# A fp32 gated conv and attention trunk on eight cores: v, k and four q tiles in one pass over the row tiles, row norms from squares of the turned x

## The chip, the cores and the metric

The kernel runs on the 8 cores of one Trainium2 chip. Every core runs the same program on its own 256 of the 2048 rows (and 64 rows ahead of them), and the cores exchange nothing. The metric is the device time of the slowest core in microseconds (us), the median of several executions. Engines: TensorE (PE: matmuls), VectorE (DVE), ScalarE (ACT), GpSimd (POOL) and SyncE (SP), which issues nearly all transfers.

## The reference, cut to what is computed

```python
h    = rms_norm(x, norm_pre)                    # x: 2048 rows of 1024, float32
proj = einsum('bsd,de->bse', h, w_in)           # w_in: 1024 x 8448
xa, b, c, za, q, k, v, zb, ga, gb = split(proj) # k, v: 128 columns, the others 1024
y_a  = (b * causal_conv3(c * xa) * silu(za)) @ w_proj_a
y_b  = (attention_with_sinks(q, k, v) * silu(zb)) @ w_proj_b   # chunks of 64, window of 128
m    = sigmoid(ga) * y_a + sigmoid(gb) * y_b
out  = x + rms_norm(m @ w_out, norm_post)
```

## The kernel before

**Numbers.** Every fp32 operand of a projection is split in two, a rounded high part and the rest. ACT writes the high part (`h_hi`, `w_hi`) by a copy, DVE the low part (`h_lo`, `w_lo`) by a subtraction that reads the high one. Each product is then three matmuls: high by high, and the two mixed ones (`three`, line 368). The factor `rstd` of the first norm is left out of `h` and put in later, when a projection leaves its bank, so the projections can begin before the norm is known.

**Tiles.** The turned x of a core lies as KT = 8 row tiles of 128 features by TH = 320 tokens (64 of them belong to the core before). A job is one output tile of 128 channels over all eight row tiles. The jobs in order: 0 is v, 1 is k (both over 320 tokens), 2 to 5 are q0 to q3, 6 to 9 are zb0 to zb3, 10 to 13 are xa0 to xa3 (all over 258 tokens), then c, za, b, the second halves, and the four token-major projections. Jobs {0,1}, {2,3,4,5} and {6,7} run side by side, row tile by row tile (`SIDE_BY_SIDE`, `channel_jobs`).

**Loads.** SP issues five head parts into `stage` (x and the v and k columns of `w_in` for row tiles 0, 1, 2-3, 4-5, 6-7: `HEAD_PARTS`, line 344), then three pieces (a piece is 128 x 1024 floats, 0.52 MB; four pieces are the 512 columns of one chunk), then the core's own rows `x_own` and the 64 rows `x_halo` (lines 348, 349), and then the other pieces. A piece goes to one of RAW = 5 raw slots, which is free when DVE has made the low part of the piece five before it. The high and low parts have RING = 8 slots; a piece's high part waits until the jobs that use the piece eight before it are done (`split_hi`).

**The norm.** `x_norm` (line 624) squares the three blocks of `x_own` and `x_halo` on ACT with a sum along the row. DVE adds eps (`x_mean`, line 853), POOL takes the power (line 1051), and PE spreads the result over the partitions (`norm_spread`, lines 479 and 484) inside jobs 2 to 5, after row tile 5 (`NORM_AFTER`). ACT copies it to `rstd`, and only then can DVE take v and k out of banks 0 and 1, the banks of jobs 6 and 7 (q needs no norm there: its scale is applied in the softmax).

**What sets the order.** All orders are written by hand: in each engine's loop over the jobs, `HI_BESIDE`, `LO_BESIDE`, `DRAINED_BESIDE` and `SPLIT_BESIDE` say which piece is split and which bank is drained at which job. Every engine works its list strictly in order; semaphores join them.

## Time and profile before

| what | value |
|---|---|
| time, median of 3 runs (lowest to highest) | 290.87 us (289.88 to 290.88) |
| profiled execution, time | 291.28 us |
| its span, slowest core (core 3) | 289.5 us |
| spans of the eight cores | 285.8 to 289.5 us |
| PE busy on core 3 | 277.6 us (96%) |
| DVE, ACT, POOL busy | 194.0, 165.8, 3.1 us |
| HBM read, written | 50.35 MB, 1.05 MB |

The profile shows the slowest core unless a row names another. Times count from that core's first instruction. In a row of the timeline the first number is the start, the second the duration, and the bracket holds the idle time of the engine before it and what ended it. Matmuls overlap in a pipeline, so the step from one start to the next is what a matmul costs, not its duration.

### The profile page before, as it was taken

The numbers are of one execution on the slowest core, as the hardware profiler recorded it, in microseconds if no ns is written. First come the engines' busy times: TensorE is split into PE (matmuls) and PEld (weight loads), VectorE is DVE, ScalarE is ACT, GpSimd is POOL, SyncE is SP. The second block draws the span as 40 slices with busy tenths as digits, with TensorE's granted clock in tenths as the row PEclk, the third lists the DMA queues.
The fourth block names the chain that finished last, engine by engine and source line by source line (L and its number), as shares of the span: only waits on it lengthen the run. The fifth ranks groups of instructions, "written<-read, shape, count | busy, mean of one in ns | idle before, by whom it ended". The sixth has DMA issues, their size and how long they took to land.

```text
span 289.5 us, 5483 instructions; the slowest of 8 cores (285.8 to 289.5 us)
## 1 busy us (share of the span) xinstructions
PE 277.6 (96%) x1866; PEld 258.0 (89%) x1866; DVE 194.0 (67%) x274; ACT 165.8 (57%) x297; POOL 3.1 (1%) x12
## 2 busy tenths in 40 slices
PE   7697999999999999999999999999999999999992
PEld 7687999999999999999999988888888888888891
DVE  2642988869968867878787666594883574479142
ACT  4636967367556628739646779659753615526020
POOL 1001000000000000000000000000000000000000
PEclk9799999999999999999999999999999999999998
DMA  6998679957726652564845442655655538523021
GB/s 172 304 299 307 184 250 186 322 163 204 221 84 208 196 178 87 207 200 102 275 155 147 147 145 74 217 168 185 231 203 162 208 126 305 162 75 144 1 75 72
DMA packets 14651, 51.76 MB, mean 179 GB/s; under 512 B 1760, under 2 KB 1760, under 8 KB 14624
## 3 DMA queue, kind: packets, MB, share of 16 engines
q1 hardware_dynamic: 14480, 51.39, 56.2%
q8 instruction: 16, 0.26, 0.4%
q14 instruction: 11, 0.09, 0.1%
q10 hardware_dynamic: 144, 0.02, 0.0%
HBM read 50.35 MB, written 1.05 MB: 178 GB/s over the span
## 4 chain that ended last, share of the span: by engine, by line
PE 88%; DMA 6%; SPq 2%; ACT 1%; issue 0%; DVE 0%; POOL 0%; DVEq 0%; POOLq 0%; ACTq 0%
PE bank L368 84%; DMA x_rows<-x_own 6%; PE bank L434 1%; PE bank L446 1%; SPq L341 1%; SPq L344 1%; PE bank L471 1%; ACT gates L624 0%; ACT gate_b L624 0%; POOL x_rstd L1051 0%; PE bank L479 0%; DVE x_rows L1033 0%; SPq L348 0%; DVEq L333 0%; POOLq L333 0%
## 5 line engine op out<-in xcount | busy, mean ns | idle before, releaser
L766 DVE TENSOR_TENSOR w_lo<-w_raw,w_hi 128x1024 fp32r<-128x1024 f32 x88 | 105.7, 1220 | 32.4 <-ACT w_hi L572 32.2
L368 PE MATMUL bank<-h_hi,w_hi 128*128 128x258 f32 (+1 forms) x400 | 114.7, 287 | 2.7 <-DVE w_lo L761 2.2
L368 PE MATMUL bank<-h_lo,w_hi 128*128 128x258 f32 (+1 forms) x400 | 113.9, 285 | 0.0
L368 PE MATMUL bank<-h_hi,w_lo 128*128 128x258 f32 (+1 forms) x400 | 113.7, 284 | 0.0
L572 ACT ACTIVATE w_hi<-w_raw 128x1024 fp32r<-128x1024 f32 x88 | 88.6, 1050 | 16.8 <-PE bank L368 8.8
L368 PEld LDWEIGHTS bank<-h_hi,w_hi 128*128 128x128 f32 x400 | 76.0, 190 | 3.1 <-issue 3.1
L368 PEld LDWEIGHTS bank<-h_lo,w_hi 128*128 128x128 f32 x400 | 76.0, 190 | 0.0
L368 PEld LDWEIGHTS bank<-h_hi,w_lo 128*128 128x128 f32 x400 | 76.0, 190 | 0.0
L368 PE MATMUL bank<-w_hi,ua_hi 128*128 128x512 f32 (+1 forms) x72 | 26.7, 371 | 0.0
L368 PE MATMUL bank<-w_hi,ua_lo 128*128 128x512 f32 (+1 forms) x72 | 26.4, 366 | 0.0
L368 PE MATMUL bank<-w_lo,ua_hi 128*128 128x512 f32 (+1 forms) x72 | 26.3, 366 | 0.0
L586 ACT ACTIVATE probs<-probs,negm,q_scale 128x128 f32<-128x128 f32 x32 | 15.4, 484 | 17.3 <-DVE negm L788 17.3
L368 PE MATMUL bank<-w_hi,h_hi 128*128 128x512 f32 x64 | 25.1, 392 | 0.0
L368 PE MATMUL bank<-w_lo,h_hi 128*128 128x512 f32 x64 | 25.0, 390 | 0.0
L368 PE MATMUL bank<-w_hi,h_lo 128*128 128x512 f32 x64 | 25.0, 390 | 0.0
L368 PEld LDWEIGHTS bank<-w_hi,ua_hi 128*128 128x128 f32 x72 | 13.6, 189 | 2.3 <-issue 0.3
L368 PEld LDWEIGHTS bank<-w_hi,ua_lo 128*128 128x128 f32 x72 | 13.6, 189 | 2.3
L368 PEld LDWEIGHTS bank<-w_lo,ua_hi 128*128 128x128 f32 x72 | 13.6, 189 | 2.1
L368 PEld LDWEIGHTS bank<-w_hi,h_lo 128*128 128x128 f32 x64 | 12.0, 188 | 2.5
L368 PEld LDWEIGHTS bank<-w_hi,h_hi 128*128 128x128 f32 x64 | 12.0, 188 | 2.3
L368 PEld LDWEIGHTS bank<-w_lo,h_hi 128*128 128x128 f32 x64 | 12.0, 188 | 2.3
L674 ACT ACTIVATE gates<-bank,half_rstd 128x512 f32<-128x512 f32 x8 | 5.5, 681 | 13.7 <-PE bank L368 13.7
(103 smaller groups left out, 286.6 us busy)
## 6 DMA issues: line engine op xcount, KB each, us to landing
w_raw<-pieces SPq DMA_DIRECT2D x88, 512.0 KB, 4.6
stage<-head SPq DMA_DIRECT2D x3, 576.0 KB, 8.5
x_rows<-x_own SPq DMA_DIRECT2D x2, 512.0 KB, 17.4
out<-x_rows SPq DMA_DIRECT2D x4, 256.0 KB, 2.1
stage<-norm_post SPq DMA_DIRECT2D x1, 512.0 KB, 9.2
stage<-head SPq DMA_DIRECT2D x1, 292.0 KB, 3.2
stage<-head SPq DMA_DIRECT2D x1, 288.0 KB, 3.5
gates<-x_halo SPq DMA_DIRECT2D x1, 256.0 KB, 18.7
```

The costliest lines, as they stand in the source:

```text
L341: sp.dma_start(w_raw[:, p % RAW, :], pieces[p]).then_inc(raw_loaded[p % RAW], 16)
L344: sp.dma_start(stage[:, HEAD_AT[n]:HEAD_AT[n + 1]], head[n]).then_inc(head_loaded[n], 16)
L368: mm = nc.tensor.matmul(dst, s, v, start=first and n == 0, stop=last and n == 2)
L434: mm = nc.tensor.matmul(scores_banks[:, c // 2, c % 2, :, :], queries[:, s % 4, c, :], keys[:, s % GROUPS, :, c * CHUNK:(c + 2) * CHUNK], ...
L446: mm = nc.tensor.transpose(bank[:, TURN_BANK, c * P:(c + 1) * P], probs[:, s % 2, c, :], ident[:, :])
L471: mm = nc.tensor.transpose(bank[:, TURN_BANK + n % 2, k * P:(k + 1) * P], merged[:, t, at:at + P], ident[:, :])
L572: A.activation(w_hi[:, p % RING, :], w_raw[:, p % RAW, :], ACT.Copy).then_inc(whi_ready, 1)
L586: A.activation(probs[:, s % 2, c, :], probs[:, s % 2, c, :], ACT.Exp, bias=negm[:, c:c + 1], scale=q_scale[:, c:c + 1], accum_out=esum[:, ...
L674: A.activation(tanh_wide[:, t, :], job_bank(j), ACT.Tanh, scale=half_rstd[:, t:t + 1]).then_inc(frees(j), 1)
L766: V.tensor_tensor(w_lo[:, p % RING, :], w_raw[:, p % RAW, :], f(w_hi[:, p % RING, :]), ALU.subtract).then_inc(wlo_ready, 1)
```

## The change

The head of the program is rebuilt.

- **One pass for six jobs.** `head_jobs` runs v, k and q0 to q3 side by side: for each row tile it issues all high by high products, then all with `h_lo`, then all with `w_lo`, each group behind its own waits. The head transfers carry the v, k and q columns (768) with each row tile of x: 0.30 MB (tile 0 with v, k), 0.26 MB (its q columns), then 0.56 MB for each of the tiles 1 to 7. ACT and DVE split tile by tile (`head_hi`, `head_lo`; tiles 0 and 1 in two steps). The next chunk is zb, which is piece 6 to 9.
- **Norm.** `x_own` and `x_halo` are no longer read for it. ACT squares each turned row tile (`x_squares`, 128 x 320), DVE adds the eight squares in four additions (`sum_squares`), PE sums over the partitions with three small matmuls (`row_means`) after jobs 6 and 7, DVE scales (`x_mean`, now two instructions, the first entry of job 6), POOL takes the power as before, and `norm_spread` comes after job 8.
- **Rows late.** `x_own` is loaded behind pieces 28 and 36, since it is now used only for the sum at the end.
- **Memory and banks.** Head and raw slots share one buffer `early`: four of the five raw slots lie where tiles 3 to 7 were, and their first loads wait for the splits and squares of those tiles. Jobs 6 and 7 get banks 4 and 5 in place of 0 and 1. ACT splits three pieces of xa before it waits for the norm.

On DVE, the head of the list before: the last row tile, the sink constants, three q pieces, the norm, two pieces (zb follows), the drains of v and k.

```order
L948 SCALAR_TENSOR_TENSOR h_lo<-stage,h_hi 128x320 [waits hhi_ready]
L953 TENSOR_SCALAR nsink<-consts 128x8 [waits consts_loaded]
L766 TENSOR_TENSOR w_lo<-w_raw,w_hi 128x1024 [waits whi_ready] x3
L853 TENSOR_SCALAR x_ms<-x_sq 128x3 [waits xsq_done]
L766 TENSOR_TENSOR w_lo<-w_raw,w_hi 128x1024 [waits whi_ready] x2
L865 TENSOR_TENSOR stage<-bank,rstd 128x320 [waits job_done,rstd_ready]
L867 TENSOR_TENSOR stage<-bank,rstd 128x320 [waits job_done]
```

And now, from the last row tile on (the first x4 are the zb pieces 6 to 9, the x3 the xa pieces 10 to 12):

```order
L818 TENSOR_TENSOR w_lo<-early,w_hi 128x768 [waits head_hi_ready]
L921 TENSOR_TENSOR x_rows<-x_rows,gates 128x640 [waits xsq_done,sums_added]
L923 TENSOR_TENSOR x_rows<-x_rows 128x320 [waits xsq_done,sums_added]
L1026 TENSOR_SCALAR nsink<-consts 128x8 [waits consts_loaded]
L822 TENSOR_TENSOR w_lo<-early,w_hi 128x1024 [waits whi_ready] x4
L994 TENSOR_TENSOR queries<-bank,queries 64x8x64 [waits qhi_ready] x4
L910 TENSOR_SCALAR x_ms<-bank 128x2 [waits means_done]
L911 TENSOR_SCALAR x_ms<-bank 64x1
L822 TENSOR_TENSOR w_lo<-early,w_hi 128x1024 [waits whi_ready] x3
L935 TENSOR_TENSOR early<-bank,rstd 128x320 [waits job_done,rstd_ready]
L937 TENSOR_TENSOR early<-bank,rstd 128x320 [waits job_done]
```

The drains of all four q tiles now stand between the zb pieces and the norm, and the norm's wait is for PE instead of ACT.

On ACT, before, after the last row tile:

```order
L572 ACTIVATE w_hi<-w_raw 128x1024 [waits raw_loaded4]
L624 ACTIVATE gate_b,x_sq<-x_rows 128x1024 [waits pool_set,consts_loaded,rows_loaded0]
L624 ACTIVATE gate_b,x_sq<-x_rows 128x1024 [waits rows_loaded1]
L624 ACTIVATE gates,x_sq<-gates 64x1024 [waits rows_loaded2]
```

And now, the last row tile, the four zb pieces and the q drains, up to the norm:

```order
L631 ACTIVATE w_hi<-early 128x768
L687 ACTIVATE gates<-early 128x320
L637 ACTIVATE w_hi<-early 128x1024 [waits consts_loaded,raw_loaded4]
L637 ACTIVATE w_hi<-early 128x1024 [waits raw_loaded0]
L637 ACTIVATE w_hi<-early 128x1024 [waits raw_loaded1,job_done]
L637 ACTIVATE w_hi<-early 128x1024 [waits raw_loaded2,job_done]
L716 ACTIVATE queries<-bank 64x8x64 [waits job_done]
L716 ACTIVATE queries<-bank 64x8x64
L716 ACTIVATE queries<-bank 64x8x64 [waits job_done]
L716 ACTIVATE queries<-bank 64x8x64
```

The waits on the three row blocks are gone; pieces 8 and 9 now wait for `job_done`, which means the end of all six head jobs.

The diff, cut to its core:

```diff
@@ tables
-HEAD_PARTS = [(0, 1), (1, 2), (2, 4), (4, 6), (6, 8)]
+HEAD_JOBS = 6
+HEAD_PARTS = [(0, 0, 2 * P), (None, 2 * P, HEAD_COLS)] + [(k, k * HEAD_COLS, (k + 1) * HEAD_COLS) for k in range(1, KT)]
+SUMS_BESIDE = {HEAD_SPLITS[-4]: (0,), HEAD_SPLITS[-2]: (1,), HEAD_SPLITS[-1]: (2, 3)}
-NORM_AFTER = 5
-TURN_V_AFTER = EARLY
+NORM_JOB, NORM_AFTER = EARLY, EARLY + 2
+MEAN_AFTER = EARLY + 1
+ROWS_AT = {28: 0, 36: 1}
+TURN_V_AFTER = 10
-FIRST_COUNTS = {1: (3, 1), 2: (1, 3, 0, 0)}
+FIRST_COUNTS = {1: (4, 0, 0, 0, 0, 0), 2: (3, 1, 0, 0)}
@@ SP
+                if raw_turn(p) == 1 and RAW_FIRST[raw_slot(p)]:
+                    sp.wait_ge(head_lo_ready, SPLITS_OF[RAW_FIRST[raw_slot(p)] - 1])
+                    sp.wait_ge(xsq_done, RAW_FIRST[raw_slot(p)] - 1)
@@ PE
+            def head_jobs():
+                for c, (k, begin, end) in enumerate(HEAD_SPLITS):
+                    tiles = [head_tile(j, k) for j in range(begin // P, end // P)]
+                    pe.wait_ge(hhi_ready, k + 1)
+                    pe.wait_ge(head_hi_ready, c + 1)
+                    for to, w, h in tiles:
+                        nc.tensor.matmul(to, w[0], h[0], start=k == 0, stop=False)
+                    pe.wait_ge(hlo_ready, k + 1)
+                    for to, w, h in tiles:
+                        nc.tensor.matmul(to, w[0], h[1], start=False, stop=False)
+                    pe.wait_ge(head_lo_ready, c + 1)
+                    for to, w, h in tiles:
+                        mm = nc.tensor.matmul(to, w[1], h[0], start=False, stop=k == KT - 1)
...
+            def row_means():
+                pe.wait_ge(sums_added, 4)
+                pe.wait_ge(*drained(EARLY - 1))
+                for n, (begin, end) in enumerate(BLOCKS):
+                    mm = nc.tensor.matmul(bank[0:end - begin, VALUE_BANK + 1, 2 * n:2 * n + 2], row_sums[:, begin:end],
+                                          mhalf[:, 0:2], start=True, stop=True)
+                mm.then_inc(means_done, 1)
@@ ACT
-                for n, rows in enumerate([x_rows[:, t, :] for t in range(NT)] + [halo_rows]):
-                    act.wait_ge(rows_loaded[n], 16)
...
+            def x_squares(n):
+                k, end = SQUARES[n]
+                A.activation(squares_of(k, end - k), xt(k, end - k), ACT.Square).then_inc(xsq_done, 1)
@@ DVE
-                dve.wait_ge(xsq_done, 1)
+                dve.wait_ge(means_done, 1)
```

## Rows read from the trace of the kernel before

**Rows 1.** The page: busy time of each engine; DMA's busy tenths in 40 slices.
```profile
PE 277.6 (96%) x1866; PEld 258.0 (89%) x1866; DVE 194.0 (67%) x274; ACT 165.8 (57%) x297; POOL 3.1 (1%) x12
...
DMA  6998679957726652564845442655655538523021
```

**Rows 2.** What PE waited for on core 3: total us, times, longest.
```profile
PE bank L368 <- DVE w_lo L761: 2.2, 1, 2.2
```

**Rows 3.** Timeline of PE on core 3, 6.23 to 32.72 us.
```profile
6.23 0.61 PE L368 MATMUL bank<-h_hi,w_hi 128*128 128x320 f32 x1
...
7.15 0.31 PE L368 MATMUL bank<-h_hi,w_hi 128*128 128x320 f32 x1
...
8.33 0.31 PE L368 MATMUL bank<-h_hi,w_lo 128*128 128x320 f32 x1
10.81 0.60 PE L368 MATMUL bank<-h_hi,w_hi 128*128 128x320 f32 x1 [2.18 <-DVE w_lo L761]
...
17.59 0.28 PE L368 MATMUL bank<-h_hi,w_hi 128*128 128x258 f32 x1
...
21.16 0.36 PE L368 MATMUL bank<-h_hi,w_hi 128*128 128x258 f32 x1 [0.56 <-DVE w_lo L766]
...
28.67 0.85 PE L479 MATMUL bank<-ident,x_rstd 128*128 128x128 f32 x6 [1.56 <-POOL x_rstd L1051]
...
29.78 0.36 PE L368 MATMUL bank<-h_hi,w_hi 128*128 128x258 f32 x1
...
32.72 0.28 PE L368 MATMUL bank<-h_hi,w_hi 128*128 128x258 f32 x1
```

**Rows 4.** Windows of core 3: busy us of each engine, PE clock, DMA share, GB/s.
```profile
10.60:14.00 3.40, 3.19 (x12) 3.22 (x13) 2.75 (x6) 2.88 (x6) 0.00 (x0) 0.51 1.08 317
```

**Rows 5.** All cores: span and mean granted clock, the shortest one.
```profile
core 0: 285.8 us, clock 0.994
```

**Rows 6.** Timeline of PE on core 0: its first matmul of zb.
```profile
29.09 0.28 PE L368 MATMUL bank<-h_hi,w_hi 128*128 128x258 f32 x1
```

**Rows 7.** Timeline of ACT on core 3: operations that a transfer released.
```profile
8.69 0.56 ACT L687 ACTIVATE h_hi<-stage 128x320 fp32r<-128x320 f32 x1 [2.67 <-DMA stage<-head]
9.16 0.61 ACT L565 ACTIVATE w_hi<-stage 128x512 fp32r<-128x512 f32 x1
...
11.01 0.56 ACT L687 ACTIVATE h_hi<-stage 128x320 fp32r<-128x320 f32 x1 [0.79 <-DMA stage<-head]
...
14.10 1.05 ACT L572 ACTIVATE w_hi<-w_raw 128x1024 fp32r<-128x1024 f32 x1
...
18.63 1.06 ACT L572 ACTIVATE w_hi<-w_raw 128x1024 fp32r<-128x1024 f32 x1 [3.48 <-DMA w_raw<-pieces]
...
22.20 1.06 ACT L624 ACTIVATE gate_b<-x_rows 128x1024 f32<-128x1024 f32 x1 [0.98 <-DMA x_rows<-x_own]
...
25.05 1.06 ACT L624 ACTIVATE gate_b<-x_rows 128x1024 f32<-128x1024 f32 x1 [1.70 <-DMA x_rows<-x_own]
...
28.39 1.06 ACT L572 ACTIVATE w_hi<-w_raw 128x1024 fp32r<-128x1024 f32 x1 [0.21 <-DMA w_raw<-pieces]
```

**Rows 8.** Core 0, by tile: squares of `x_own`, min/median/max ns, first and last start.
```profile
L624 ACT ACTIVATE gate_b<-x_rows x2: 1062/1062/1063, 18.8 to 21.0; 128x1024 f32<-128x1024 f32 x2
```

**Rows 9.** Timeline of ACT and DVE on core 3: low parts, drains of q, keys.
```profile
9.87 0.69 DVE L761 TENSOR_TENSOR w_lo<-stage,w_hi 128x512 fp32r<-128x512 f32 x1
...
15.25 1.23 DVE L766 TENSOR_TENSOR w_lo<-w_raw,w_hi 128x1024 fp32r<-128x1024 f32 x1 [0.17 <-ACT w_hi L572]
...
33.74 1.20 ACT L655 ACTIVATE queries<-bank 64x512 fp32r<-64x512 f32 x2
34.96 1.91 ACT L644 ACTIVATE keys<-stage 64x320 fp32r<-64x320 f32 x4
35.04 1.39 DVE L924 TENSOR_TENSOR queries<-bank,queries 64x512 fp32r<-64x512 f32 x2
...
36.98 1.99 DVE L914 TENSOR_TENSOR keys<-stage,keys 64x320 fp32r<-64x320 f32 x4 [0.55 <-ACT keys L644]
```

More of the change, by code:

```diff
@@ L75 @@
     FIRST_JOB.append(len(JOBS))
-    if kind == "kv":
-        JOBS += [("v", 0, first, 0), ("k", 0, first, 1)]
-        PIECES += [chunk] * 2
+    if kind == "kvq":
+        JOBS += [("v", 0, first, 0), ("k", 0, first, 1)] + [("q", n, first, n) for n in range(4)]
+        PIECES += [chunk] * HEAD_PIECES
     elif kind in TOKEN_MAJOR:
@@ L136, with splits @@
 GATES = [(kind, tile) for kind, tile, _, n in JOBS if kind in ("za", "zb") and n % 2 == 1]
-FIRST_COUNTS = {1: (3, 1), 2: (1, 3, 0, 0)}
+FIRST_COUNTS = {1: (4, 0, 0, 0, 0, 0), 2: (3, 1, 0, 0)}
 HI_COUNTS = {4: (1, 2, 1, 0), 2: (2, 2)}
 LO_COUNTS = {4: (0, 2, 1, 1), 2: (1, 3)}
-def splits(counts, ahead):
-    beside = {j: [] for j in range(-1, len(JOBS))}
+def splits(counts):
+    beside = {j: [] for j in range(len(JOBS))}
     for chunk in range(1, len(CHUNKS) + 1):
@@ L152, in splits @@
         jobs = range(FIRST_JOB[chunk - 1], FIRST_JOB[chunk])
-        for j, n in zip(jobs, FIRST_COUNTS.get(chunk, counts[len(jobs)])):
-            beside[j - ahead * (chunk in FIRST_COUNTS)] += pieces[:n]
+        for j, n in zip(jobs, FIRST_COUNTS.get(chunk, counts[len(jobs)] if len(jobs) in counts else ())):
+            beside[j] += pieces[:n]
             pieces = pieces[n:]
     return beside
-HI_BESIDE = splits(HI_COUNTS, 1)
-LO_BESIDE = splits(LO_COUNTS, 0)
+HI_BESIDE = splits(HI_COUNTS)
+LO_BESIDE = splits(LO_COUNTS)
 def build_program():
@@ L290, in f, with raw_slot, raw_turn, wlo_count @@
         return ap.bitcast(f32)
-    def kv_signal(n, part_ready, piece_ready):
-        ends = sum(PIECE_ENDS[:n + 1])
-        return (piece_ready, ends) if PIECE_ENDS[n] else (part_ready, n + 1 - ends)
+    def raw_slot(p):
+        return (p - HEAD_PIECES - 1) % RAW
+    def raw_turn(p):
+        return sum(raw_slot(o) == raw_slot(p) for o in range(HEAD_PIECES, p + 1))
+    def wlo_count(p):
+        return p + 1 - HEAD_PIECES
     def job_bank(j):
@@ L1104, in lay_out @@
         own = padded[core * T:core * T + TH].T.reshape(KT, P, TH).transpose(1, 0, 2)
-        kv = np.concatenate(list(pieces[:KV_PIECES]), axis=1).reshape(P, KT, KV)
-        head = [np.concatenate([own[:, begin:end].reshape(P, -1), kv[:, begin:end].reshape(P, -1)], axis=1)
-                for begin, end in HEAD_PARTS]
+        head = [np.concatenate(([] if k is None else [own[:, k]]) + [kvq[:, begin:end]], axis=1)
+                for k, begin, end in HEAD_PARTS]
         head[0] = np.concatenate([by_partition(a["norm_pre"][0]), head[0]], axis=1)
```

262 lines of the change are left out of this document (143 added, 119 removed).

## The prediction

> **What bounds the kernel now.** I read the page first: PE is busy 96% of the span [rows 1], so the rest of the program is near its floor and only PE's waits and its slow stretches can be won. The waits by releaser come next. The list for PE on core 3 has four entries, all before 30 us; the longest is 2.2 us for a low part of v and k [rows 2], the others are the start, 1.56 us for the norm and 0.56 us for the first q piece [rows 3]. The timeline of PE then gives the whole account of the head on core 3 [rows 3]. The first real matmul at 6.23 has no idle time before it: the warm-up matmuls run until then, so nothing that is ready earlier can start PE earlier. Row tiles 0 and 1 are done at 8.33 + 0.15 = 8.48, and PE resumes at 10.81: 2.33 us lost. Then it runs at half clock for a stretch (0.51 in the window from 10.6 to 14.0, the 1.2 GHz level, right behind the idle time) [rows 4]. From 10.81 to 17.59 it does 36 matmuls of 320 columns; at full clock one costs 0.147 us (7.15 to 8.33 is eight steps) [rows 3], so 36 cost 5.28 us and the stretch took 6.78: 1.5 us lost to the clock. A matmul of 258 columns costs 0.119 us (32.72 - 29.78 = 2.94 us for 24 of them, the first ones a little slower). The 96 of q0 to q3 are 11.4 us. They ran from 17.59 to 32.72, with 0.71 us lost for the first q piece (last start 20.33, next would be 20.45, came at 21.16) [rows 3], 1.71 us for the norm, and 1.11 us for the norm's own matmuls (28.67 to 29.78) [rows 3].
>
> So core 3 loses 2.33 + 1.5 + 0.71 + 1.71 = 6.25 us in the head. Behind it there is nothing: from its first zb matmul to the end of its span core 3 takes 289.45 - 32.72 = 256.7 us [rows 3], and core 0, which kept its clock and never waited for the norm, takes 285.8 - 29.09 = 256.7 us [rows 5, 6]. The cores differ by their heads alone. The time of the program is that of the slowest head.
>
> **The change, part by part.** *PE work of the new head.* From 6.23: 48 matmuls of 320 columns at 0.147 (7.06 us), 0.48 us for the slow first three (6.23 to 7.15 where 0.44 would do) [rows 3], 96 of 258 at 0.119 (11.43 us). Without waits the head would end at 25.2, and a row tile costs 2.31 us.
>
> *Can the transfers follow?* The landings on core 3 by what had been asked for until then [rows 7]: 1.18 MB at 8.7, 1.77 MB at 11.0, 2.89 MB by 14.1, 3.41 MB at 18.6, 4.46 MB at 22.2, 4.98 MB at 25.0, 6.29 MB at 28.4. The same stream now brings 1.12 MB with tile 1, 0.56 more with each next tile, and 4.46 MB with tile 7. Read between those points, tile 1 lands at 8.4, tile 2 at 10.6, tile 5 (3.35 MB) at 18.0, tile 6 at 20.0, tile 7 at 22.2, then piece 6 (4.98 MB) at 25.0, piece 7 at 26.4, piece 8 at 27.7, piece 9 at 29.1.
>
> *First gap, tiles 1 and 2.* PE is done with tile 0 at 9.03. Tile 1: ACT starts `h_hi` at 8.4, `w_hi` 0.47 later for 0.4 us, and PE follows an engine's end by 0.25 us (low part ends 9.87 + 0.69 = 10.56, PE at 10.81) [rows 3, 9]: 9.5. The two other groups follow their own low parts; the v and k groups end 0.6 us behind schedule. Tile 2: landing 10.6, 0.47 for `h_hi` and 0.83 for 768 columns (between 0.61 for 512 and 1.05 for 1024) [rows 7], 0.25: 12.15 against 11.94. Together 0.8 us on core 3, in place of 2.33. PE needs only the high parts to begin, which is why 1.3 us of chain is enough where it was 2.1.
>
> *Second gap, tile 5.* It is due at 9.03 + 0.8 + 4 x 2.31 = 19.1 and ready at 18.0 + 1.55 = 19.55: 0.45 us. Tiles 6 and 7 are in time (21.55 for 21.9, 23.75 for 24.2). The head ends at 26.5. ACT has h_hi, w_hi and a square per tile, about 1.7 us, DVE about 1.35 us and four additions: both under 2.31, so the squares lie beside PE.
>
> *Third gap, piece 6.* It lands at 25.0, its high part takes 1.05 and the low one 1.23 [rows 7, 9]; with two hand-overs PE can start zb at 27.6: 1.1 us. Piece 7 is in time. Pieces 8 and 9 may be split only when the six jobs are done, but they are needed 2.9 and 4.3 us into zb, and are ready after 2.5 and 3.6.
>
> *Fourth gap, the q drains.* The sums over rows on PE wait until bank 7 is free, and that is the last q drain. On ACT the drains stand behind piece 9 (landing 29.1, done 30.2): 2 x 1.20 us; on DVE behind its low part (31.5): 2 x 1.39 us [rows 9]. That is 34.3, while jobs 6 and 7 (48 matmuls, 5.7 us) end at 33.3: 1.0 us. This wait is new.
>
> *Work added to PE.* Three tiny matmuls. The nearest rows are the whole `norm_spread`, five matmuls for 1.11 us [rows 3]: so between 0 and 1.1 us; I take 0.6. The norm's chain behind it (two DVE instructions, POOL under 1 us) lies under job 8 (2.86 us), and costs up to 1 us only if that job is missing. DVE waits there with three xa pieces behind it, 3.6 us of work, which xa needs some 6.8 us after the sums: hidden. v and k leave their banks 1.5 us after the spread, while job 10 wants bank 0 after 2.9 us. Job 12 wants the bank of zb2 and zb3 9.0 us after the spread (three jobs of 2.86 and the turn of v). DVE frees it after v and k (1.5), a piece (1.23), a gate of 512 columns (0.69), its tanh on ACT (0.61, as 512 columns), the keys on ACT (1.91) and on DVE (1.99) and the second gate (0.69) [rows 7, 9]: 8.6, about 8.8 with hand-overs. That is covered by 0.2 us; if it isn't, it costs what DVE is late, 0 to 1 us.
>
> *Loads.* 0.26 MB less to read. `x_own` behind pieces 28 and 36 puts a piece back by some 2 us where DMA is about half busy [rows 1]; pieces are asked for five ahead, 14 us of PE work: free, else up to 2 us once.
>
> *Sum for core 3.* End of head 26.5, + 1.1 + 1.0 + 1.11 (spread) + 0.6 + 256.7 = 287.0 us, against 289.5. *For a core like core 0*, whose rows landed 3.4 to 4 us earlier (18.8 and 21.0 against 22.2 and 25.0) [rows 7, 8]: no gap at tile 5 or piece 6; at tiles 1 and 2 the 0.8 of core 3 up to 1.4, of which I take 1.0, so the head ends at 26.2; the q drains then hang on the end of the head: pieces 8 and 9 high 2.1 us, drains 2.4 on ACT, DVE done 6.4 us after the head where jobs 6 and 7 take 5.7: 0.7 us. Sum 26.2 + 0.7 + 1.1 + 0.6 + 256.7 = 285.3 us. If such a core still loses its clock for one stretch (1.5 us as above, up to 1.7 for a window of 3.4 at half), it is at 287.0 as well.
>
> **How this stands to the median.** The profiled execution took 291.28 us with a span of 289.5: 1.8 around it. It was 0.4 above the median of the runs. So a slowest core of 287.0 means 288.8 in a profiled execution, 288.4 as a median.
>
> **The rivals.** *A, clean:* no core is late with its transfers and none loses its clock: 285.3 + 1.4 = 286.7 us. For it: the gaps are 0.8 to 1.4 us where one was 2.3. Against it: one core in eight was late by 3 us in this execution, and of the three runs (289.9, 290.9, 290.9) none is as low as a set of cores without such a one would give. *B, both on one core, or DMA as the new bound:* core 3 as above and a slow stretch, 287.0 + 1.7 + 1.4 = 290.1; or landings 2 us later still, since nothing is taken from the stream that PE now eats faster. Then what the merged pass wins is given back at zb. *C, the clock is lost again and again:* PE now works in bursts of 2.3 us with possible waits at tile 1, 2, 5, zb and the sums. In the trace the idle time of 2.2 us was followed by a stretch of half clock [rows 2, 4], at 1.5 us. Three such stretches on one core, 4.5 to 5 us, bring 287.0 + 3 x 1.6 + 1.4 = 293.2: slower. It decides from the third stretch on; two give 291.6, which is not yet told from 290.9. Against it: in the trace the clock was back for good once PE was dense.
> The Trainium skill (TensorE: Matmul & The Clock Gate, section "HAM oscillation — how this bites in real kernels") describes a kernel whose short bursts between transfer waits lost the clock at every row tile; by that rule C would be the outcome if each tile is waited for, while by the landings above at most three of eight are.
> *D, the change doesn't remove the wait:* the squares stand in ACT's list between the splits of two tiles, and each could put the next tile back by 0.47 us, 2 us over the tiles that are late: 289.0 to 290.4. Against it: ACT was idle before every head transfer it waited for [rows 7].
>
> **How the numbers follow.** Forecast (one late core, or one slow stretch, slowest core 287.0): 0.43, 288.4 us. A: 0.25. B: 0.17. D or a late bank at job 12: 0.08. C: 0.07. What a measurement can tell from no change is about 0.5%, 1.45 us, so faster means under 289.4. The forecast and A are faster, and about a third of B and D: 0.76. Same: 0.17. Slower: 0.07. The range takes in A with the added matmuls at nothing (286.1) and B with its landings late (290.6).
>
> **What would show it.** Right: first real matmul still at 6.2; PE's waits in the head under 1.5 us each; a wait of 0.5 to 1 us before the three new matmuls, released by DVE's last q drain; no PE wait on POOL's result; 245.3 us from the first xa matmul to the end of the span (256.7 less 96 zb matmuls). Wrong: a PE wait of over 2 us at a tile (transfers slower), one at job 12 (DVE late), a DMA wait of PE near pieces 29 to 41, or more than one stretch at half clock on a core.

## The result: slower by 0.8%, and the profile after

| what | before | changed |
|---|---|---|
| time, median of 7 runs each | 290.75 us | 293.93 us |
| ratio, 95% interval | | 1.0079 [1.0049, 1.011] |
| profiled execution, time | 291.28 us | 292.01 us |
| spans of the eight cores | 285.8 to 289.5 us | 287.5 to 290.4 us |

Some executions of either kernel have two or more cores at a lower clock for much of their time and take over 300 us (three of the seven of the changed kernel); they are left out of every ratio and every median core below. The other four of the changed kernel took 292.0 to 293.9 us. A later comparison repeated the ratio (e12: 1.0083).

The spans and the mean granted TensorE clock of the cores of the changed kernel:

```profile
core 0: 290.2 us, clock 0.993
core 1: 289.6 us, clock 0.995
core 2: 287.5 us, clock 0.994
...
core 5: 290.4 us, clock 0.991
core 6: 287.6 us, clock 0.995
core 7: 289.2 us, clock 0.996
```

In before one core was late and seven were within 1.8 us. Now two cores are early and six are late. What PE waited for on the slowest core, 5 (us in total, times, longest); the first line is the start of the program:

```profile
PE bank L553 <- POOL ident L1117: 2.0, 1, 2.0
PE bank L444 <- ACT w_hi L631: 1.5, 2, 1.0
PE bank L532 <- DVE queries L994: 1.2, 1, 1.2
PE bank L402 <- DVE w_lo L822: 0.6, 1, 0.6
PE bank L402 <- issue: 0.4, 1, 0.4
```

The wait of 2.2 us [rows 2] has become 1.5 us in two pieces, the wait for the norm is gone, and three new ones stand behind the head: for a zb piece, ahead of the sums, and one that is listed as "issue" and lies at 98 us. PE's timeline on the same core gives their places (tile waits, first zb matmul, zb wait, sums, spread):

```profile
9.76 0.53 PE L444 MATMUL bank<-h_hi,w_hi 128*128 128x320 f32 x2 [1.04 <-ACT w_hi L631]
...
12.82 1.00 PE L444 MATMUL bank<-h_hi,w_hi 128*128 128x320 f32 x6 [0.41 <-ACT w_hi L631]
...
26.81 0.28 PE L402 MATMUL bank<-h_hi,w_hi 128*128 128x258 f32 x1
...
31.83 0.36 PE L402 MATMUL bank<-h_hi,w_hi 128*128 128x258 f32 x1 [0.56 <-DVE w_lo L822]
...
34.67 0.79 PE L532 MATMUL bank<-mhalf,x_rows 128*128 128x2 f32 x6 [1.17 <-DVE queries L994]
...
39.87 0.78 PE L541 MATMUL bank<-ident,x_rstd 128*128 128x128 f32 x6
```

The pass does what it was made for: zb starts at 26.81 where it was 29.09 and 32.72 [rows 3, 6]. What it gains is given back behind it, on this core in part by the clock. The window from 36.2 to 39.6 (busy us of each engine, granted clock, DMA share, GB/s):

```profile
36.20:39.60 3.40, 3.40 (x18) 3.40 (x17) 3.12 (x3) 0.00 (x0) 1.57 (x1) 0.50 0.44 118
```

That is the 1.2 GHz level. It begins 1.5 us after PE came out of the idle time ahead of the sums, and it costs 1.7 us. Core 0, the second slowest, has the same stretch at 36.7 to 40.1. The other six kept their clock and took 287.5 to 289.9 us, so without any such stretch this execution would have been only 0.5 us shorter on its slowest core.

The chain that leads to the sums is in the timelines of ACT and DVE on core 5 (pieces 8 and 9, the drains of q):

```profile
27.07 1.06 ACT L637 ACTIVATE w_hi<-early 128x1024 fp32r<-128x1024 f32 x1 [2.38 <-PE bank L452]
29.30 1.06 ACT L637 ACTIVATE w_hi<-early 128x1024 fp32r<-128x1024 f32 x1 [1.17 <-DMA early<-pieces]
30.26 2.42 ACT L716 ACTIVATE queries<-bank 64x512 fp32r<-64x512 f32 x4
```

```profile
30.46 1.23 DVE L822 TENSOR_TENSOR w_lo<-early,w_hi 128x1024 fp32r<-128x1024 f32 x1 [1.00 <-ACT w_hi L637]
31.71 2.81 DVE L994 TENSOR_TENSOR queries<-bank,queries 64x512 fp32r<-64x512 f32 x4
```

Piece 9 comes off its transfer at 29.30, DVE is done with q at 34.52, and PE follows at 34.67. On six of the eight cores ACT waited for the transfer of piece 9 and began to split it at 29.1 to 30.0 us; on the two early ones, 2 and 6, it did not wait. Core 4 is the slowest core that kept its clock (289.9 us). ACT at piece 9, then PE's waits for pieces 8 and 9 and ahead of the sums:

```profile
29.99 1.06 ACT L637 ACTIVATE w_hi<-early 128x1024 fp32r<-128x1024 f32 x1 [1.92 <-DMA early<-pieces]
```

```profile
29.55 0.36 PE L402 MATMUL bank<-h_hi,w_hi 128*128 128x258 f32 x1 [0.34 <-DVE w_lo L822]
...
32.52 0.36 PE L402 MATMUL bank<-h_hi,w_hi 128*128 128x258 f32 x1 [1.30 <-DVE w_lo L822]
...
35.37 0.79 PE L532 MATMUL bank<-mhalf,x_rows 128*128 128x2 f32 x6 [1.18 <-DVE queries L994]
```

The account of the whole program, by the medians of the eight cores of each profiled execution (start of the first zb matmul, from there to the first xa matmul, from there to the end of the span):

| us | before | changed |
|---|---|---|
| first zb matmul | 30.3 | 26.65 |
| zb stage, with all that was moved into it | 11.9 | 16.05 |
| from the first xa matmul to the end | 244.85 | 246.6 |

The head gives 3.65 us, and the two rows below take 5.9. The turn of v, about 0.5 us, has moved from the second row to the third.

**Behind the head.** Core 2 had neither a zb wait nor a half-clock stretch, and still took 287.5 - 26.49 = 261.0 us from the first zb matmul to the end, against 256.7 before. Part of that is one DVE instruction. Its timeline on core 2, in before:

```profile
61.66 0.69 DVE L883 TENSOR_TENSOR stage<-bank,stage 128x516 f32<-128x516 f32 x1
62.27 0.15 DVE L795 TENSOR_TENSOR den<-esum,esink 128x4 f32<-128x4 f32 x1
...
66.25 0.69 DVE L883 TENSOR_TENSOR stage<-bank,stage 128x516 f32<-128x516 f32 x1
```

and in the changed kernel:

```profile
61.70 0.69 DVE L953 TENSOR_TENSOR early<-bank,early 128x516 f32<-128x516 f32 x1
62.31 0.68 DVE L1075 TENSOR_TENSOR v_lo<-bank,v_hi 128x512 fp32r<-128x512 f32 x1
...
66.89 0.69 DVE L953 TENSOR_TENSOR early<-bank,early 128x516 f32<-128x516 f32 x1
```

The turn of v now follows job 10 instead of job 6, and `v_lo` hangs on it by a fixed distance of five jobs. So it now falls between two products of c, and all that DVE does behind it is late: by 0.64 us here, until `pt_lo` at 95 us, for which PE waits. PE on core 2 steps 0.69 us from one matmul to the next there, where 0.12 is usual:

```profile
94.89 0.28 PE L402 MATMUL bank<-h_hi,w_lo 128*128 128x258 f32 x1
95.58 0.35 PE L402 MATMUL bank<-pt_hi,v_hi 128*128 128x256 f32 x1 [0.41 <-issue]
```

This is the entry "issue" of the list above.

### The profile page after: what moved, and what is told of

It is laid out like the page before. It is cut to its first block, busy times and chain, and to the rows that moved or that the text cites. A ratio compares the mean times of both kernels' runs of the same rounds, so it can differ in the third digit from the quotient of the medians.

```text
span 290.4 us, 5539 instructions; the slowest of 8 cores (287.5 to 290.4 us)
## 1 busy us (share of the span) xinstructions
PE 279.0 (96%) x1872; PEld 258.5 (89%) x1872; DVE 196.9 (68%) x280; ACT 165.4 (57%) x300; POOL 4.1 (1%) x12
## 4 chain that ended last, share of the span: by engine, by line
PE 86%; DMA 7%; DVE 2%; issue 1%; ACT 1%; SPq 1%; DVEq 0%; POOLq 0%; ACTq 0%
PE bank L402 82%; DMA early<-head 5%; DMA early<-pieces 2%; PE bank L486 1%; PE bank L498 1%; SPq L376 1%; DVE queries L994 1%; PE bank L523 1%; ACT h_hi L749 0%; ACT queries L716 0%; DVE w_lo L818 0%; PE bank L532 0%; DVE x_rows L1107 0%; ACT w_hi L631 0%; DVEq L362 0%
## 5 line engine op out<-in xcount | busy, mean ns | idle before, releaser
L822 DVE TENSOR_TENSOR w_lo<-early,w_hi 128x1024 fp32r<-128x1024 f32 x84 | 100.8, 1220 | 30.0 <-ACT w_hi L637 29.7
L402 PE MATMUL bank<-h_hi,w_hi 128*128 128x258 f32 x352 | 100.6, 286 | 0.6 <-DVE w_lo L822 0.6
L402 PE MATMUL bank<-h_lo,w_hi 128*128 128x258 f32 x352 | 99.8, 284 | 0.0
L402 PE MATMUL bank<-h_hi,w_lo 128*128 128x258 f32 x352 | 99.8, 284 | 0.0
L637 ACT ACTIVATE w_hi<-early 128x1024 fp32r<-128x1024 f32 x84 | 84.4, 1049 | 16.0 <-PE bank L402 11.0
L402 PEld LDWEIGHTS bank<-h_hi,w_hi 128*128 128x128 f32 x352 | 67.0, 190 | 0.9 <-issue 0.9
L402 PEld LDWEIGHTS bank<-h_lo,w_hi 128*128 128x128 f32 x352 | 67.1, 191 | 0.0
L402 PEld LDWEIGHTS bank<-h_hi,w_lo 128*128 128x128 f32 x352 | 67.0, 190 | 0.0
## 6 DMA issues: line engine op xcount, KB each, us to landing
early<-head SPq DMA_DIRECT2D x1, 292.0 KB, 3.9
```

What stands on the lines that cost most here:

```text
L402: mm = nc.tensor.matmul(dst, s, v, start=first and n == 0, stop=last and n == 2)
L637: A.activation(w_hi[:, p % RING, :], w_raw[:, raw_slot(p), :], ACT.Copy).then_inc(whi_ready, 1)
L822: V.tensor_tensor(w_lo[:, p % RING, :], w_raw[:, raw_slot(p), :], f(w_hi[:, p % RING, :]), ALU.subtract).then_inc(wlo_ready, 1)
```

## The experiments

Each had five rounds against the kernel before on its own chip. The last column is the median over all cores of the executions that the ratio counts, which shows what the slowest core hides. The diffs are cut to the lines that matter.

| run | ratio [95% interval] | median core, us |
|---|---|---|
| before, in these jobs | 1 | 287.1 to 287.2 |
| changed kernel; again (e12) | 1.0079 [1.0049, 1.011]; 1.0083 [1.0045, 1.0121] | 289.6; 288.9 |
| e1 no sums | 1.0129 [1.0109, 1.0149] | 291.3 |
| e2 sums in job 8 | 1.0023 [1.0006, 1.0041] | 288.1 |
| e3 small zb loads | 0.9967 [0.9947, 0.9987] | 287.2 |
| e4 filled wait | 1.0058 [1.0035, 1.0081] | 288.6 |
| e5 = e2 + four xa | 1.0012 [0.9993, 1.003] | 287.4 |
| e6 norm alone | 1.0134 [1.0109, 1.0159] | 290.6 |
| e7 = e2 + e3 | 0.9978 [0.996, 0.9997] | 287.2 |
| e8 `v_lo` early | 1.009 [1.0057, 1.0123] | 288.4 |
| e9 = e5 + `v_lo` early | 1.0006 [0.9979, 1.0033] | 286.8 |
| e10 norm alone, behind q | 1.0167 [1.0144, 1.0191] | 291.2 |
| e13 pass alone, three xa | 1.0091 [1.0059, 1.0123] | 289.4 |
| e14 = e13 + `v_lo` early | 1.0056 [1.0021, 1.0091] | 288.6 |

**e1, the sums taken away.**

```diff
-                if j == MEAN_AFTER:
-                    row_means()
-                dve.wait_ge(means_done, 1)
-                V.tensor_scalar(x_ms[:, 0:NT], means[:, 0:NT], -2.0 / D, EPS, ALU.mult, ALU.add)
+                V.tensor_scalar(x_ms[:, 0:NT], x_ms[:, 0:NT], 1.0, EPS, ALU.mult, ALU.add)
```

> The changed kernel without the sums over rows on TensorE: the three small matmuls and their wait for the last q drain are left out, and the norm is computed from a constant, so the row sums are missing from the result. Theory 1 (the late norm on TensorE costs it: 1.2 us of waiting, 0.8 us of small matmuls, and a stretch at half clock that follows the idle time, 1.6 us, on the cores that decide): the wait and the matmuls vanish, no core shows a half-clock stretch at 36 to 40 us, slowest span near 287.5 us, time 289.0 against 292.5 of the change, below before by about 0.5%. Rival (the transfers decide and the end of the head is late anyway): TensorE waits the same time elsewhere, at the pieces of zb or at job 8, and the time stays within 0.7 us of the change.

Neither: slower still. The wait moved to the spread. PE and POOL on core 0:

```profile
38.67 1.22 PE L540 MATMUL bank<-ident,x_rstd 128*128 128x128 f32 x6 [2.79 <-POOL x_rstd L1121]
```

```profile
34.43 3.98 POOL L1121 TENSOR_TENSOR x_rstd<-x_ms,mhalf 128x3 f32<-128x3 f32 x1 [32.06 <-DVE x_ms L907]
```

and behind it the granted clock was 0.50 for 6.8 us (39.0 to 45.8). POOL's instruction took 3.98 us, more than either theory had; it is taken up at the end. The run says nothing on the cost of the sums, but something on the cost of a wait: 2.8 us idle, and 3.4 us more by the clock, on five of the eight cores.

**e2, the sums after row tile 3 of job 8, the spread after row tile 1 of job 9.**

```diff
+MEANS_IN, SPREAD_IN = (EARLY + 2, 3), (EARLY + 3, 1)
                 for k in range(KT):
                     mm = channel_tile(j, k, tokens)
+                    if (j, k) == MEANS_IN:
+                        row_means()
+                    if (j, k) == SPREAD_IN:
+                        norm_spread()
```

> The changed kernel with the sums over rows issued in the middle of job 8 (after its row tile 3) and the spread in the middle of job 9 (after its row tile 1); nothing is left out. Theory 1: the 1.2 us wait before the sums is gone, since the last q drain is over by then, and with it the half-clock stretch behind it; the small matmuls (0.8 us) stay. Slowest span 288.0 to 288.5, time about 290.0, even with before. VectorE frees the bank of job 12 some 0.5 us late, as the spread is nearer to it. Rival: as the transfers decide, the wait comes back at job 8 or 9, time 292.

Theory 1: 0.56% given back, and no core of the profiled execution had a half-clock stretch, though five of them waited 1.1 to 1.7 us for a zb piece. The wait of 1.2 us is replaced by 0.5 us for the bank of job 12 and 0.2 for POOL. The profiled executions of e5 and e9, which have the sums in the same place, show no such stretch either: none on 24 cores. Those of the changed kernel, e12 and e8 show seven on 24 cores, five behind the wait ahead of the sums and two behind one for a zb piece.

**e3, of pieces 7 to 9 only 128 of 1024 columns loaded.**

```diff
-                sp.dma_start(w_raw[:, raw_slot(p), :], pieces[p - HEAD_PIECES])
+                n = 128 if p in (7, 8, 9) else PIECE
+                sp.dma_start(w_raw[:, raw_slot(p), 0:n], pieces[p - HEAD_PIECES][:, 0:n])
```

> The changed kernel with pieces 7, 8 and 9 (three of the four zb pieces) loaded in their first 128 columns only, so that 1.4 MB less is moved ahead of zb; the other columns hold what was there, and the zb part of the result is wrong. Theory 2 (late transfers are most of it: with all six jobs in one pass TensorE reaches zb before its pieces): TensorE's waits at zb (0.6 to 1.6 us) vanish, the wait before the sums falls from 1.2 to about 0.7, since the q drains then hang on the end of the head alone, time 290.5 or less. Theory 1 (order of the norm, not transfers): waits at zb vanish, but the cores that decide had only 0.6 us of them, so the time falls by 0.6 to 1.0 us, to 291.7.

Theory 2: 1.1% given back, the largest single effect. In its profiled execution the zb waits are gone on all cores, and the half-clock stretches behind the head with them. In the changed kernel the transfers run without a gap from the head into zb; its windows on core 5 (DMA share and GB/s at the end):

```profile
6.20:26.80 20.60, 19.15 (x144) 18.60 (x145) 16.30 (x25) 14.52 (x26) 0.00 (x0) 1.00 0.93 276
26.80:34.67 7.87, 6.14 (x50) 5.79 (x49) 5.21 (x6) 6.34 (x9) 0.00 (x0) 1.00 0.98 282
```

In e3 the wait ahead of the sums is 0.9 us on every core, and no clock is lost behind it. Core 4 waited 2.8 us at row tile 1 (`PE bank L445 <- ACT w_hi L632`), had a granted clock of 0.50 from 11.7 to 15.1 and took 289.9 us, while the other seven took 287.0 to 287.8. One of these, core 0, waited 2.0 us at the same place and kept its clock.

**e4, ten unread matmuls in place of the idle time ahead of the sums.**

```diff
+                    pe.wait_ge(*drained(3))
+                    for _ in range(FILL):
+                        nc.tensor.matmul(bank[:, JOB_BANK[3], 0:TC], h_hi[:, 0, 0:P], h_hi[:, 1, TH - TC:], start=True, stop=True)
                     row_means()
```

> The changed kernel with ten matmuls of 258 columns that nobody reads (1.2 us) between jobs 6 and 7 and the sums, in a bank that is free by then: TensorE does useless work where it stood idle. If the idle time is what lets the clock fall there, no core shows a half-clock stretch at 36 to 40 us and the slowest span falls from 290.4 to about 289.6, while cores that had kept their clock stay as they were. If the clock falls for another reason (the small matmuls, or the gaps at the row tiles), two of eight cores lose it as before.

0.2% given back, within the noise of either interval. No core of the profiled execution lost its clock at 36 to 40 us, as the first of the two readings had it. But core 1 lost it from 32.6 to 36.0, behind a wait of 1.9 us for a zb piece:

```profile
32.60:36.00 3.40, 3.40 (x18) 3.40 (x17) 2.42 (x4) 3.35 (x5) 0.00 (x0) 0.51 0.90 275
```

So the clock does not hang on this one wait: it also fell behind another idle time of PE. That the idle time ahead of the sums makes it fall there is borne out by the executions named under e2, but two cores in one profile against none in another is too little to show it by e4 alone.

**e5, e2 with the fourth xa piece ahead of the norm.**

```diff
-FIRST_COUNTS = {1: (4, 0, 0, 0, 0, 0), 2: (3, 1, 0, 0)}
+FIRST_COUNTS = {1: (4, 0, 0, 0, 0, 0), 2: (4, 0, 0, 0)}
```

> The kernel of the run before it (sums after row tile 3 of job 8, spread after row tile 1 of job 9), with the fourth xa piece split ahead of the norm instead of behind it. In that kernel PE waited 0.5 us on every core for the bank of job 12, which DVE frees after v, k, one piece, a gate and the keys. Theory 1 (that wait is DVE being late by its own list): one piece less stands ahead of the bank, so the 0.5 us goes and the ratio falls from 1.0023 to 1.000 to 1.001. Rival (DVE is as late as its other inputs, ACT's tanh and keys): the wait stays at 0.3 to 0.5 us and the ratio stays at 1.002 to 1.003.

Theory 1: the wait at job 12 is gone on all cores, and the ratio is 1.0012.

**e7, e2 and e3 together.**

> Sums after row tile 3 of job 8 and spread after row tile 1 of job 9, and of pieces 7, 8 and 9 only the first 128 columns loaded (the output is then not the reference's): both suspected causes taken away at once. Alone they gave 1.0023 and 0.9967, against 1.0079 for the changed kernel. Theory 1 (two costs that add, the late zb pieces and the wait before the sums with the clock lost behind it): 1.0079 - 0.0056 - 0.0112 = 0.991, 287.5 us. Rival (each removal mainly takes away the same half-clock stretch, so they do not add): 0.996 to 0.997, as with the transfers alone.

The rival's size is nearly met (0.9978): they don't add. With e3 alone the median core is at 287.2 us, with both at 287.2. Its reason is not what the profiles show, since neither e3 nor e7 has a half-clock stretch behind the head. With zb on time the wait ahead of the sums is 0.9 us in e3; in e7 it is gone, and 0.5 us for the bank of job 12 and 0.2 for POOL stand in its place, as in e2. e7 without the wait at job 12 (the edit of e5) was not tried.

**e6, the norm half alone in the kernel before.** The rows are not loaded for it, and its work stands between the splits of the head:

```diff
+                if k == HEAD_PARTS[n][1] - 1:
+                    for i in range(*HEAD_PARTS[n]):
+                        x_squares(i)
...
+                if k == 5:
+                    sum_squares(0)
+            for step in (1, 2, 3):
+                sum_squares(step)
...
+                    if NORM_JOB in jobs and k == MEAN_AFTER:
+                        row_means()
```

> The norm part of the change alone, in the kernel before: its five head parts, jobs {0,1} and {2..5} as they were; the rows are no longer loaded for the norm, ACT squares the turned x, DVE adds, PE sums after row tile 1 of jobs 2 to 5, the spread stays after row tile 5, x_own is loaded behind pieces 28 and 36. Theory 1 (what made the changed kernel slower is the stream of the merged pass and the place of the norm behind it, not this way to compute the norm): 1.19 MB go out of the load queue ahead of the q pieces and of zb, the wait for the norm of 1.7 us on the late core goes, three small matmuls cost 0.8 us: no wait on POOL, slowest core 287.0 to 288.3, ratio 0.990 to 0.996. Rival (the new sums are themselves the cost, through ACT's eight squares and DVE's four additions between the splits of the head): the head ends later than before on every core, ratio 1.002 to 1.008.

Slower, by the rival's mechanism and by more than its price (1.0134 where 1.008 was its highest). DVE on core 0:

```profile
15.00 0.81 DVE L879 TENSOR_TENSOR x_rows<-x_rows 128x640 f32<-128x640 f32 x1
15.92 0.83 DVE L879 TENSOR_TENSOR x_rows<-x_rows,gates 128x640 f32<-128x640 f32 x1
16.85 0.49 DVE L881 TENSOR_TENSOR x_rows<-x_rows 128x320 f32<-128x320 f32 x1
```

The additions take 2.3 us ahead of the first q piece, for which PE then waited (1.3 to 1.8 us on six cores). Six of the eight cores also ran at half clock for 3.4 or 6.8 us between 9 and 24 us, where four did in before.

**e10, the same with the work behind the q pieces.**

```diff
+                if p == KV_PIECES + 1:
+                    for i in range(2, KT):
+                        x_squares(i)
...
-MEAN_AFTER = 1
+MEAN_AFTER = 3
```

> The norm part of the change alone in the kernel before, again, but with the work placed behind what the head needs: the squares of row tiles 2 to 7 behind the high part of the second q piece, DVE's four additions behind the third q piece, sums on PE after row tile 3 of jobs 2 to 5. With the additions ahead of the first q piece it gave 1.0134, with a PE wait of 1.8 us for that piece on nearly every core. Theory 1 (the squares and additions cost only by standing ahead of a split; the load queue is 1.3 MB shorter): the 1.8 us wait goes, no wait on POOL, head as in before plus 0.8 us for the sums, typical cores 286.5, and no core late for its rows: ratio 0.994 to 1.000. Rival (that the half-clock stretches in e6 came with the transfers being closer together, not with the order): ratio 1.004 to 1.010 by half-clock stretches at 9 to 18 us on most cores, the idle time for tiles 2 and 3 as long as there.

Neither. The wait for the q piece went, but the sums now waited for DVE's last addition on PE (1.2 to 2.7 us, `PE bank L489 <- DVE x_rows L883`), and the three cores that waited longest (2.5 to 2.7 us) lost their clock right behind it, from 26.0, 26.1 and 27.5 us on. In two placements the norm from squares has cost the kernel before 1.3% and 1.7%. A later place for the sums in that kernel was not tried.

**e11, e13, e14, the pass half alone.** `head_jobs` with the norm as before: `x_own` and `x_halo` loaded behind piece 9, no squares of the turned x, no sums.

```diff
+                if p == HEAD_PIECES + 3:
+                    for t in range(NT):
+                        sp.dma_start(x_rows[:, t, :], x_own[t]).then_inc(rows_loaded[t], 16)
+                    sp.dma_start(halo_rows, x_halo).then_inc(rows_loaded[NT], 16)
...
+SPREAD_IN = (EARLY + 3, 3)
-FIRST_COUNTS = {1: (4, 0, 0, 0, 0, 0), 2: (3, 1, 0, 0)}
+FIRST_COUNTS = {1: (4, 0, 0, 0, 0, 0), 2: (1, 3, 0, 0)}
```

That is e11; e13 and e14 have (3, 1, 0, 0) again.

> The other half of the change alone: the merged pass over v, k and q, with the norm as in the kernel before (x_own and x_halo loaded, here behind piece 9; three squares with a sum along the row on ACT behind the q drains; spread inside job 9 after row tile 3; no squares of the turned x, no additions, no sums on PE). Of the xa pieces one is split ahead of v and k, three behind. Worked out from the landings at 0.29 MB a us: pieces up to 9 land as in the changed kernel, the rows at 31 to 34 us, piece 10 at 35.4, so x is known at 37.3 and the spread at 37.6 hardly waits. Theory 1 (both halves carry a cost of their own: the pass by its late zb pieces, the new norm by its sums and their wait): the 0.8 us of the sums and the 1.2 us wait ahead of them go, xa pieces come up to 1 us late in their place, ratio 1.000 to 1.005. Rival (the pass is only affordable because the rows left the load queue): waits of 2 to 4 us at the spread and at xa, a half-clock stretch behind them, ratio 1.008 to 1.02.

No execution of e11 is left for a ratio; those of its cores that kept their clock took 288.4 to 291.2 us. The spread hardly waited. PE lost 1.0 us and more for xa pieces and 1.7 us at job 12, both behind a DVE list that had three pieces in a row too late. e13 puts them earlier:

> The pass alone with the norm as before (x_own and x_halo loaded behind piece 9, spread inside job 9), with three xa pieces split ahead of v and k in place of one. In the trace of the kernel with one, on core 0, the rows were squared at 30.84 to 34.1 with no transfer waited for, ACT then idled 1.91 us and DVE 0.81 + 1.12 us around the norm, while PE lost 1.0 us for the xa pieces and 1.7 us for job 12's bank, which DVE frees 3.5 us later because three pieces stand ahead of the gate. Theory 1 (those waits are the order's, and the new norm's sums and their wait are what the whole change pays in this half): both go, clean cores at 285.8 to 286.5 us, ratio 0.994 to 0.999. Rival (loaded rows make the pass late by the load queue): PE waits 1 us or more for pieces 8 to 12, median core 288 or more, ratio 1.004 to 1.010.

> The kernel of e13 with the low part of v made at the end of job 14 in place of job 15. Theory 1: 0.5 us less on every core than e13, clean cores at 285.2 to 286.0 us, ratio 0.992 to 0.997, so faster than both kernels. Rival (as for e13): ratio above 1.002.

The rival holds in both (1.0091 and 1.0056). In e13 PE waited 0.4 to 2.3 us at job 10 for the bank of v (`DVE early L903`), since v stands behind pieces 11 and 12 in DVE's list, and these are late by their transfers. ACT on core 0 of e13:

```profile
37.40 1.06 ACT L615 ACTIVATE w_hi<-early 128x1024 fp32r<-128x1024 f32 x1 [0.36 <-DMA early<-pieces]
39.12 1.06 ACT L615 ACTIVATE w_hi<-early 128x1024 fp32r<-128x1024 f32 x1 [0.66 <-DMA early<-pieces]
```

In the changed kernel (core 5) the same three pieces are split from 32.71 on without a wait. So with the rows loaded behind piece 9 the pass has no gain; another place for the rows was not tried. e14 lies some 0.75 us under e13 in the median core, so the early `v_lo` is worth about as much here as in the changed kernel.

**e8, e9, `v_lo` one job earlier** (alone, and on top of e5).

```diff
-                if j == TURN_V_AFTER + 5:
+                if j == TURN_V_AFTER + 4:
```

> The changed kernel with one DVE instruction moved: the low part of the turned v (128 x 512, 0.68 us) is made at the end of job 14's list instead of job 15's, where DVE idles 2.2 us for ACT's exponentials. In the trace of the changed kernel it stands at 62.31 us between two products of c, so that the second one starts at 66.89 where before had 66.25, and PE loses 0.2 us at 67 and 0.55 us at 95 on every core. Theory 1 (the 0.75 us lost behind the head is this one instruction, which came four jobs later with the turn of v): both stalls go, span minus 0.7 us on every core, ratio 1.0079 to 1.005. Rival (DVE is late there because the norm's drains came late, whatever stands in its list): the stalls stay, ratio 1.007 to 1.009.

> The changed kernel with sums after row tile 3 of job 8, spread after row tile 1 of job 9, four xa pieces split ahead of the norm, and the low part of v at the end of job 14. Without the last edit it gave 1.0012 with cores of 286.5 to 287.8 us. Theory 1: 0.7 us less on every core, 285.8 to 287.1 us where no half-clock stretch falls, ratio 0.997 to 0.999: just ahead of the kernel before. Rival: the ratio stays at 1.001 to 1.002.

In e8 the stall at 67 us is gone on every core and the step at 95 us is 0.41 us at most, where 0.65 to 0.70 stood: theory 1 as to the mechanism. The ratio missed it: 1.009, by its interval [1.0057, 1.0123] not to be told from the changed kernel's. The fastest cores took 286.7 to 287.0 us, where they took 287.5 and 287.6, but the slowest of the profiled execution is as slow as ever (291.7 us): core 7 waited 2.2 us for a zb piece and ran 6.8 us at half clock behind it. A gain on every core that a rare and larger loss hides shows in the median core (288.4, against 289.6 and 288.9), not in the time.

e9 is the best form of the whole change with nothing left out. Some of its eight cores:

```profile
core 0: 286.7 us, clock 0.993
core 1: 287.5 us, clock 0.996
core 2: 286.3 us, clock 0.994
...
core 5: 286.0 us, clock 0.993
core 6: 286.0 us, clock 0.996
```

Its ratio is 1.0006 [0.9979, 1.0033], between those of the theory and of the rival: even with before. Its median core is 0.3 us ahead of before; its slowest core is not (288.4 us on average, against 288.1 in the same job).

**e12, the changed kernel again.**

> The changed kernel itself, in the same job as the pass alone, to see how far its ratio of 1.0079 and the spans of its cores repeat on another chip. In its four undisturbed runs the median core took 289.6 us and the slowest one 291.3 on average; the kernel before, on the chips of the experiments, 287.1 and 288.2 to 288.5. Theory 1 (the loss lies in places that every execution shows, and the slowest of eight cores adds a half-clock stretch that falls on another core each time): ratio 1.006 to 1.011, median core 1.5 us or more over that of before, the core of the largest span another one in each run. Rival (the first comparison caught a bad chip): ratio within 0.995 to 1.004.

Theory 1: 1.0083, with the median core 1.7 us over that of before. Of its profiled execution cores 2, 3, 5 and 7 lost their clock, at 33 to 37 us; in the first one it was cores 0 and 5.

## Why the prediction was wrong

The forecast was 288.4 us, in a range of 286.1 to 290.6. The measured median of 293.9 is 5.5 us above it, and the four executions that the ratio counts (292.0 to 293.9) lie 3.6 to 5.5 above. Two steps failed. The sum for a core like core 0 had no term for the landing of pieces 8 and 9, and six of eight cores waited for a zb piece (0.3 to 1.6 us). And the 256.7 us behind the head, taken as fixed, grew by 1.2 to 1.6 us on every core. Core 1, a middle one of the changed kernel, shows both without a half-clock stretch: forecast 26.2 for the head, 13.8 for the zb stage and 245.3 behind it, measured 26.96, 15.84 and 246.77, which is 289.6 in place of 285.3. By its steps:

- **First real matmul at 6.23, no wait for rows or for POOL, no DMA wait near pieces 29 to 41:** held (6.07 on core 5). *The head's end* nearly so: 26.5 forecast for a late core, 26.2 for the others; measured 26.2 to 27.3 on the eight.
- **No zb piece late but piece 6, and that on a late core only:** failed, and by e3 it is the largest miss. ACT began piece 6 at 21.2 to 22.8 us, early on every core, where 25.0 was forecast for the late one. Piece 9 was the late one. Its landing had been worked out for core 3, at 29.1 us; for a core like core 0 it was taken to be no limit, since the rows had landed 3.4 to 4 us earlier there. In the changed kernel it came at 29.1 to 30.0 us on six of eight cores. The prediction had pieces 8 and 9 "needed 2.9 and 4.3 us into zb", and "ready after 2.5 and 3.6"; on core 5 piece 9 was ready after 5.0. e3 prices the late transfers at 1.1%, together with the half-clock stretches behind them.
- **The gaps at the row tiles:** 0.8 to 1.0 us forecast at tiles 1 and 2, 0.2 to 1.7 measured; 0.45 at tile 5 of a late core, none measured. No core had more than one half-clock stretch, so rival C did not come about.
- **The wait before the sums:** the place and the releaser were right, the size was 1.0 and 0.7 us, and measured 0.9 to 1.2. *The sums:* 0.6 forecast, 0.78 measured.
- **Late transfers or one slow stretch:** the forecast gave the slowest core one of the two. Core 5 had both: 0.6 us of waiting for zb, 1.2 us ahead of the sums, and then 3.4 us at half clock. That is rival B's mechanism, which had 17% and a price of 290.1 us; the profiled execution took 292.0. But cores 1, 3 and 4 took 289.6 to 289.9 us without a half-clock stretch, where the forecast had 285.3 to 287.0. The waits and the rest behind the head, not the clock, are most of the miss.
- **"Behind it there is nothing", 256.7 us on every core:** failed. In before PE has no wait behind its head on any core. The change moves the turn of v by four jobs, and the prediction followed this on PE and for job 12's bank, but not to `v_lo` on DVE, which is tied to it. Core 2 took 261.0 us behind the head where the terms for such a core (0.7 + 1.1 + 0.6 + 256.7) gave 259.1: 0.4 by the wait and the sums, 0.75 by the two stalls of `v_lo`, 0.4 between the last matmul and the end of the span (281.26 to 287.5, where before had 280.79 to 286.6), and 0.35 in small steps that I did not trace further. The sign named for being right, 245.3 us from the first xa matmul to the end of the span, was missed on every core: 246.5 to 246.9.
- **The bank of job 12, covered by 0.2 us:** held as written (no wait there in the changed kernel), and e2 showed how thin that was: there the wait appeared, 0.5 us on every core.
- **The 289.5 us of core 3 as the time to beat:** a bad base. Over the executions of before that count in these experiments the slowest core took 288.1 to 288.5 us on average, and about one core in ten took over 288. The 6.25 us that core 3 lost were real, but no usual loss. From a base of 288.3 the same sum leaves 1.3 us to win in place of 2.5, before any of the new costs.

**Where the gain went.** Against core 0 of before, the earliest, the merged pass ends the head 2.6 us earlier (26.5 against 29.09), of which 1.1 us is only the spread that now comes later; against the median core it is 3.65 and 2.55. Of the 1.5 us that are left against core 0, all and more is paid out again for the sums (0.8) and the wait ahead of them (0.9 to 1.2), and zb's transfers, `v_lo` and the half-clock stretches behind the new waits come on top. e9 takes all but the sums and the transfers away and ends where before was. In the placements that were tried, neither half gains alone: the pass without the new norm is 0.6 to 0.9% slower (e14, e13), the norm without the pass 1.3 to 1.7% (e6, e10).

**What stays open.** What decides on which core the clock is lost, at idle times of the same length, isn't settled. Nor is why the transfers of pieces 8 and 9 reach two cores in time and six late. The 0.4 us at the end of the span were not tried.

## What to carry to other kernels

Where a stage is fed by transfers that already fill the DMA engines (0.93 to 0.98 here), packing its work closer makes it end earlier, and the next stage then waits for its pieces. The idle time can cost a second time by the clock. So work out the landings of the next stage too, and for the early cores as well as the late one. Before a step is moved, list all that is numbered from it (here `TURN_V_AFTER + 5`), on every engine. And take the base of a sum from many executions: where each of eight cores can lose 1.7 us by chance, the slowest core of one profile can be an outlier, and the median core of several runs shows a gain of 0.3 us (e9) that the time does not.
